# Sample tokens' high and low parts side by side in the product with w_o

## The chip, the cores and the metric

The kernel runs on one core of a Trainium2 chip. The metric is the device time of one execution in microseconds (us). Before the change three executions took 1328.44, 1323.58 and 1322.95 us, median 1323.58.

The engines are TensorE (PE in the rows; PEld is its weight load), VectorE (DVE), ScalarE (ACT), GpSimd (POOL) and SyncE (SP), which here issues the large transfers. Each runs its own program in order, and they wait for each other through semaphores.

## The reference

One layer of a decoder on 320 tokens, of which 256 are a prompt and 64 are "sample" tokens (8 sequences of 8). What matters here:

```
proj = x @ w_in + b_in                  # u, v | p | q | three gates
h = sig(g_A)*A + sig(g_B)*B + sig(g_M)*M     # three branches, 1024 channels
x = LN1(ALPHA * x + h @ w_o)            # w_o is 1024 x 1024   <- the change is here
logits = x @ w_r + b_r                  # router, top 4 of 32 experts
x = LN2(ALPHA * x + MoE(x))             # per expert w1 1024 x 2048, w2 1024 x 1024
```

Everything is float32. The 32 experts' weights are 12.58 MB each.

## The kernel before

**Stages.** The head (0 to about 373 us) computes everything up to the router and the slot of every token in its experts; then come 16 pairs of experts, in which the weights stream through six large buffers (`big`, 2 MB each, and one `spare`); then the last normalisation. SP loads a big buffer as soon as TensorE has finished with it, so the stream of transfers starts again when TensorE begins the first expert.

**Products in the head.** A float32 product is made from three products of a rounded format (fp32r): a value is split into a high part (rounded) and a low part (the rest), and high·high + low·high + high·low is summed in PSUM. For the weights, ScalarE makes the high part (`high`, a copy into `w_hi`, two buffers in turn) and then GpSimd makes the low part in place of the loaded slot (`lows`, L541, `ring_lo`), both 128 x 2048 elements. A new `w_hi` is written only when TensorE has finished with the one two keys before it (`last_use`).

**The product with w_o** (`to_tokens`, L1352 to 1375). Tokens are the stationary side: 128 x 128 blocks of h transposed (`hT_hi`, `hT_lo`), of 128, 128 and 64 columns for token tiles 0, 1 and 2. The weights stream in slots of 256 columns, w_o in four of them (s = 0 to 3). The order is written out in `TOKEN_ORDER`: (0,0) (0,1) (0,2) (1,0) (1,1) (2,0) (2,1) (2,2) (3,0) (3,1), as (slot, token tile). Tile 2, the samples, takes two slots at once into one PSUM bank: 2 x 3 x 8 = 48 matmuls with 64 stationary columns. PSUM has eight banks, used in the order of `head_tiles`.

**Behind it.** VectorE adds each result to ALPHA times x (L1134), takes statistics (L1142), and where a token tile is complete it goes through the normalisation: mean and variance (L841, L842), root on ScalarE (L637), reciprocal and shift (L854, L855), then VectorE normalises the left half of the row (`normal_left`, L847) and ScalarE the right half (`normal_right`, L643). This goes in the order (2, 0, 1) of token tiles. ScalarE then copies the row into `x_hi` (`halve`, L755). GpSimd makes `x_lo` for token tile 2 (L598); it waits for `halve(2)` and for TensorE's last matmul with w_o. TensorE transposes the rows (x1T, L1604), copies go out of PSUM (L398), and the router product follows (L1331). Between them stand matmuls whose result nobody reads (`keep_clock`, L1592): 4 before the router product of tile 2, 9 before `rank`. Once, after (0,0), VectorE also splits the expert bias `b1x` into three bf16 parts (`three_parts`, L1101 to 1103).

Of the kernel before, what the change touches and what calls it, by code (L numbers as in the profile page):

```python
# [16 lines left out]
F32 = mybir.dt.float32  # L17
F32R = mybir.dt.float32r
BF16 = mybir.dt.bfloat16
I32 = mybir.dt.int32  # L20
ALU = mybir.AluOpType
# [3 lines left out]
P = 128  # L25
D = 1024
KD = D // P
SEQ, NB, LS = 256, 8, 8
T = SEQ + NB * LS
# [68 lines left out]
SPLITS = [key for key in SLOTS if key[0] not in ("mem", "kc", "vc")]  # L98
# [10 lines left out]
def build(nc, a, o):  # L109

    ctx = ExitStack()
    with ctx:
        def sem(name):
            return ctx.enter_context(nc.semaphore(name))
# [10 lines left out]
        def at(name, shape, off, dt=F32):  # L125
            return nc.alloc_sbuf_tensor_at(name, shape, dt, offset=off)

        def small(name, shape, dt=F32):
# [18 lines left out]
        x = at("x", [P, 3, D], rX)  # L147
# [11 lines left out]
        hT_hi = at("hT_hi", [P, KD, T], rC, F32R)  # L159
# [7 lines left out]
        rE = region(23040)  # L167
# [7 lines left out]
        ext = [at(f"ext{i}", [P, PG, EXT], rE + 7296 * i) for i in range(3)]  # L175
        b2x = at("b2x", [3 * NE, D], rE + 8192)
        x_hi = at("x_hi", [P, 3, D], rE, F32R)
        ln2 = at("ln2", [P, 2, D], rE + 12288)
        b2s = at("b2s", [3 * NE, D], rE + 20480, BF16)
        rF = region(10240)  # L180
# [18 lines left out]
        hT_lo = at("hT_lo", [P, KD, T], rJ, F32R)  # L199
# [77 lines left out]
        w_high, w_low, x_high, mem_high, a_high, a_low, o_high, yb_high, h_high, h_low = (sem(n) for n in (  # L277
            "w_high", "w_low", "x_high", "mem_high", "a_high", "a_low", "o_high", "yb_high", "h_high", "h_low"))

        gb1_in, ones_ready, wr_ready, rt_bias = (sem(n) for n in ("gb1_in", "ones_ready", "wr_ready", "rt_bias"))  # L280
        v_norm, wsT_ready, a_ready = (sem(n) for n in ("v_norm", "wsT_ready", "a_ready"))
        var_ready, std_ready, rstd_ready = sem("var_ready"), sem("std_ready"), sem("rstd_ready")
        sm_max, sm_done, qmask_ready, d_ready, h_added = (sem(n) for n in (
# [21 lines left out]
        def bank(*key):  # L305
            return ps[:, TILES[key] % 8, :]

        def full(*key):

            return bank_full[TILES[key] % 8], TILES[key] // 8 + 1  # L310

        def fills(*key):
            return bank_full[TILES[key] % 8], 1

        def frees(*key):
            return bank_free[TILES[key] % 8], 1

        def copied(*key):

            return bank_free[TILES[key] % 8], TILES[key] // 8 + 1  # L320
# [7 lines left out]
        def parts(*key, k=KD):  # L328

            hi = w_hi[:, SPLITS.index(key) % 2, :]  # L330
            lo = ring_lo[:, SLOTS[key] % HR, :]
            return [v.rearrange("p (k n) -> p k n", k=k) for v in (hi, lo)]
# [276 lines left out]
        def _(act):  # L609
# [13 lines left out]
            def high_after(*key):  # L623

                high(*SPLITS[SPLITS.index(key) + 2])
# [66 lines left out]
            for h in range(HEADS):  # L692
                act.wait_ge(sm_max, h + 1)
                for lt in range(2):
                    j = 2 * h + lt
                    ins = act.activation(Pp[:, h, lt, :], bank("sc", h)[:, lt * MEM:(lt + 1) * MEM], ACT.Exp,
                                         bias=nmx[:, j:j + 1], scale=SCALE, accum_out=ssum[:, j:j + 1])
# [39 lines left out]
            for gk, wk, first in (("gB", "wb", KD), ("gM", "wm", 2 * KD)):  # L737
                for i in range(2):
# [6 lines left out]
                            act.wait_ge(h_added, KD + c + 1)  # L745
                            act.copy(hT_hi[:, c, :], hT[:, c, :]).then_inc(h_high, 1)
                    high_after(wk, i)
            for i in range(2):
                high_after("wo", i)
            def halve(tt):  # L750

                r = slice(0, ROWS[tt])
# [76 lines left out]
        def _(dve):  # L829
            n = [0]  # L830
# [51 lines left out]
            for g, w in enumerate(WINDOWS):  # L882
                ins = dve.tensor_scalar(ratio[:, g, :], pos_f[:, :], float(w), None, ALU.min)
# [10 lines left out]
            for nth, tt in enumerate(TILE_ORDER):  # L894
                r = slice(0, ROWS[tt])
# [4 lines left out]
            for nth, tt in enumerate(TILE_ORDER):  # L900
                r = slice(0, ROWS[tt])
                for h in range(2):
                    dve.wait_ge(*copied("vt", tt, h))
                    ins = dve.bn_stats(stats[r, tt, h, :], vn[r, tt, HALF * h:HALF * h + HALF])
# [91 lines left out]
            for h in range(HEADS):  # L996
                dve.wait_ge(*copied("sc", h))
                link(dve.reciprocal(rsum[:, 2 * h:2 * h + 2], ssum[:, 2 * h:2 * h + 2]))
                for lt in range(2):
                    ins = dve.tensor_scalar(Pp[:, h, lt, :], Pp[:, h, lt, :], rsum[:, 2 * h + lt:2 * h + lt + 1],  # L1000
                                            None, ALU.mult)
# [33 lines left out]
            for i in range(2):  # L1035
                dve.wait_ge(*full("so", i))
                cols = slice(SEQ + 32 * i, SEQ + 32 * i + 32)
# [20 lines left out]
            for step, out in enumerate((e1, e2, e1, e2)):  # L1058
                w = 1 << step
# [3 lines left out]
            for g in range(PG):  # L1063
                s = (e1, e2)[g % 2][:, g, HIST:2 * HIST + 1]
# [64 lines left out]
            for s, tt in TOKEN_ORDER:  # L1129
                out = bank("wo", s, tt)  # L1130
                r, n_slots = slice(0, ROWS[tt]), 2 if tt == 2 else 1
                dve.wait_ge(*full("wo", s, tt))
                cols = slice(256 * s, 256 * (s + n_slots))
                dve.scalar_tensor_tensor(out=x[r, tt, cols], in0=x[r, tt, cols], scalar=ALPHA,  # L1134
                                         in1=out[r, 0:256 * n_slots], op0=ALU.mult, op1=ALU.add)\
                   .then_inc(*frees("wo", s, tt))
                if (s, tt) == (0, 0):
                    dve.wait_ge(b1_in, 48)
                    three_parts(b1s, b1x).then_inc(ebias_ready, 1)
                dve.wait_ge(*copied("wo", s, tt))  # L1140
                for j in range(n_slots):
                    ins = dve.bn_stats(stats[r, tt, s + j, :], x[r, tt, 256 * (s + j):256 * (s + j + 1)])  # L1142
                if s + n_slots == 4:
                    nth = TILE_ORDER.index(tt)
                    link(ins)
                    moments(tt, 4, 4 + nth)
                    inverse(tt, 4 + nth)
                    normal_left(tt).then_inc(x1_left, 1)
# [171 lines left out]
        def _(pe):  # L1320
# [32 lines left out]
            def to_tokens(kind, srcT, high, low):  # L1353


                def product(out, tokens, s, k, step, **flags):

                    w = parts(kind, s)
                    src, w = ((srcT[0], w[0]), (srcT[1], w[0]), (srcT[0], w[1]))[step]
                    return pe.matmul(out, src[:, k, tokens], w[:, k, :], **flags)  # L1360

                for s, tt in TOKEN_ORDER:
                    out = opens(kind, s, tt)
                    ss = (s,) if tt < 2 else (s, s + 1)
                    tokens = slice(P * tt, P * tt + ROWS[tt])
                    for j, sj in enumerate(ss):
                        order = [(step, k) for step in range(3) for k in range(KD)]
                        if (s, tt) == (0, 0):
                            order = [(step, k) for step in (0, 2, 1) for k in range(KD - 1)]
                            order += [(step, KD - 1) for step in (0, 2, 1)]  # L1370
                        for n, (step, k) in enumerate(order):
                            if k == 0:
                                pe.wait_ge(w_high if step < 2 else w_low, SPLITS.index((kind, sj)) + 1)
                            if (s, tt) == (0, 0):
                                pe.wait_ge((high, low, high)[step], k + 1)
                            ins = product(out[0:ROWS[tt], 256 * j:256 * j + 256], tokens, sj, k, step,
                                          start=(n == 0), stop=(n == len(order) - 1))
                    ins.then_inc(*fills(kind, s, tt))

            xT, aT, ybT, oT, hT_parts = (xT_hi, xT_lo), (aT_hi, aT_lo), (ybT_hi, ybT_lo), (oT_hi, oT_lo), (hT_hi, hT_lo)  # L1380
# [417 lines left out]
```

## Time and profile before

| | us |
|---|---|
| median of three executions | 1323.58 |
| the profiled execution | 1323.05 |
| its span, first to last instruction | 1320.9 |
| TensorE busy | 1266.2 (96%) |
| VectorE busy | 436.7 (33%) |
| ScalarE busy | 273.7 (21%) |
| GpSimd busy | 213.0 (16%) |
| product with w_o on TensorE | about 314.7 to 352.1 |
| first expert matmul | 373.0 |

The 2.2 us between the profiled execution and its span lie before its first and after its last instruction. Starts in a timeline are microseconds from the start of the span. A group of merged rows has the start of its first instruction and the time until its last one ends. The idle time in square brackets is that of the engine just before the row, with what ended it.

### The profile page before, as it was taken

The page shows a single profiled execution, that of the slowest core. Times are in us where ns is not written, and L with a number is a line of the kernel's source. Part 1 is how long each engine was busy: PE and PEld are TensorE (multiplying, and loading weights), DVE is VectorE, ACT ScalarE, POOL GpSimd, SP SyncE. Part 2 cuts the span into 40 slices and gives each one's busy share as a digit, 9 for nine tenths or more (in the row PEclk, how much of TensorE's full clock was granted, in tenths as well). Part 3 has the DMA queues.
Part 4 walks back from the last instruction along what each step waited for, and adds up shares of the span by engine and source line. Part 5 has one row for each costly group of instructions (what it writes and reads, how often), then busy time and mean ns, then how long its engine had stood idle before and what let it go on. Part 6 is the DMA issues. An engine that isn't in the chain of part 4 may idle for free.

```text
span 1320.9 us, 16137 instructions
## 1 busy us (share of the span) xinstructions
PE 1266.2 (96%) x6478; PEld 656.3 (50%) x6478; DVE 436.7 (33%) x794; ACT 273.7 (21%) x457; POOL 213.0 (16%) x94
## 2 busy tenths in 40 slices
PE   7999899999999999999999999999999999999994
PEld 7989799998943333333333333333333333333331
DVE  3553492386841221322222231212212221221225
ACT  3434433333321010111101011110101111010112
POOL 5665077755400000000000000000000000000001
PEclk9999999999999999999999999999999999999997
DMA  9554676644759999999999999999999999999991
GB/s 320 183 168 136 224 228 192 195 160 166 306 237 420 427 428 429 428 429 429 429 428 428 429 429 428 429 429 426 429 428 429 429 429 429 427 428 429 429 393 41
DMA packets 76731, 464.82 MB, mean 352 GB/s; under 512 B 5105, under 2 KB 43557, under 8 KB 52016
## 3 DMA queue, kind: packets, MB, share of 16 engines
q1 hardware_dynamic: 75104, 459.18, 85.3%
q0 software_dynamic: 1520, 5.12, 1.3%
q8 instruction: 26, 0.43, 0.1%
q14 instruction: 9, 0.07, 0.0%
q10 hardware_dynamic: 72, 0.03, 0.0%
HBM read 461.52 MB, written 2.90 MB: 352 GB/s over the span
## 4 chain that ended last, share of the span: by engine, by line
PE 76%; DMA 15%; ACT 4%; DVE 2%; POOL 1%; issue 1%; SPq 0%; ACTq 0%; DVEq 0%
PE ps L1687 28%; PE ps L1349 16%; DMA big<-in_w 14%; PE ps L1730 13%; PE ps L1660 6%; PE ps L1331 4%; PE ps L1360 2%; ACT xg L782 2%; PE ps L1641 2%; POOL ring_lo L541 1%; ACT actT L796 1%; PE ps L1436 1%; PE ps L1455 1%; ACT w_hi L621 1%; PE ps L1682 1%
## 5 line engine op out<-in xcount | busy, mean ns | idle before, releaser
L1687 PE MATMUL ps<-big,xg 128*64 128x512 f32 x2048 | 463.0, 596 | 9.6 <-DMA big<-in_w 9.3
L1687 PEld LDWEIGHTS ps<-big,xg 128*64 128x64 f32 x2048 | 139.9, 136 | 296.8 <-issue 272.0
L541 POOL TENSOR_TENSOR ring_lo<-ring,w_hi 128x2048 fp32r<-128x2048 f32 x39 | 186.5, 4789 | 111.8 <-ACT w_hi L621 111.7
L1730 PE MATMUL ps<-big,actT 128*64 128x512 f32 x768 | 173.5, 601 | 7.2 <-ACT actT L796 5.2
L593 POOL TENSOR_TENSOR yacc<-yacc,ln 128x512 f32<-128x512 f32 x2 | 2.9, 1462 | 954.2 <-ACT yacc L643 954.2
L791 ACT ACTIVATE sg<-gm 128x512 f32<-128x512 f32 x32 | 20.2, 631 | 519.7 <-DVE gm L1247 519.7
L1247 DVE TENSOR_SCALAR gm<-ps 128x512 f32<-128x512 f32 x32 | 22.1, 692 | 293.6 <-PE ps L1687 293.6
L1730 PEld LDWEIGHTS ps<-big,actT 128*64 128x64 f32 x768 | 52.6, 138 | 115.3 <-issue 92.7
L1218 DVE TENSOR_TENSOR yacc<-ps,yacc 128x512 f32<-128x512 f32 (+1 forms) x90 | 61.9, 688 | 144.8 <-PE ps L1660 144.5
L1211 DVE COPY ypair<-ps 64x512 f32<-64x512 f32 x32 | 22.2, 694 | 258.8 <-PE ps L1730 258.8
L1660 PE MATMUL ps<-ypair,pickT 128*128 128x512 f32 (+1 forms) x180 | 96.5, 631 | 0.0
L621 ACT CAST w_hi<-ring 128x2048 fp32r<-128x2048 f32 x39 | 74.0, 1900 | 44.8 <-PE ps L1349 28.6
L1349 PE MATMUL ps<-xT_hi,w_hi 128*128 128x320 f32 x384 | 65.7, 314 | 2.0 <-DVE w_hi L868 2.0
L799 ACT COPY ypair<-ps 64x512 f32<-64x512 f32 x32 | 18.5, 578 | 231.7 <-PE ps L1730 231.7
L1349 PE MATMUL ps<-xT_hi,ring_lo 128*128 128x320 f32 x384 | 64.4, 310 | 2.1 <-POOL ring_lo L541 2.1
L1349 PE MATMUL ps<-xT_lo,w_hi 128*128 128x320 f32 x384 | 65.0, 312 | 0.0
L1349 PEld LDWEIGHTS ps<-xT_hi,w_hi 128*128 128x128 f32 x384 | 59.1, 191 | 2.3 <-issue 2.1
L1349 PEld LDWEIGHTS ps<-xT_hi,ring_lo 128*128 128x128 f32 x384 | 58.2, 188 | 2.9 <-POOL ring_lo L541 2.9
L1349 PEld LDWEIGHTS ps<-xT_lo,w_hi 128*128 128x128 f32 x384 | 59.3, 191 | 0.0
L1730 PE MATMUL ps<-spare,actT 128*64 128x512 f32 x256 | 57.6, 592 | 0.0
L1660 PEld LDWEIGHTS ps<-ypair,pickT 128*128 128x128 f32 (+1 forms) x180 | 24.8, 170 | 62.9 <-issue 62.9
L782 ACT ACTIVATE xg<-ps,gb 128x128 f32<-128x128 f32 x136 | 51.0, 456 | 3.0
(286 smaller groups left out, 1165.9 us busy)
## 6 DMA issues: line engine op xcount, KB each, us to landing
big<-in_w SPq DMA_DIRECT2D x176, 2048.0 KB, 21.3
spare<-in_w SPq DMA_DIRECT2D x16, 2048.0 KB, 22.3
ring<-in_w_in SPq DMA_DIRECT2D x24, 1024.0 KB, 6.2
ring<-in_cache_mem_k SPq DMA_DIRECT2D x4, 1024.0 KB, 5.4
ring<-in_cache_mem_v SPq DMA_DIRECT2D x4, 1024.0 KB, 6.6
ring<-in_w_a_out SPq DMA_DIRECT2D x4, 1024.0 KB, 9.8
ring<-in_w_o SPq DMA_DIRECT2D x4, 1024.0 KB, 4.9
ring<-in_w_mk SPq DMA_DIRECT2D x2, 1024.0 KB, 5.2
```

Of the source, the lines that this page charges most:

```text
L541: pool.tensor_tensor(ring_lo[:, SLOTS[key] % HR, :], slot(*key), w_hi[:, SPLITS.index(key) % 2, :].bitcast(F32), ALU.subtract)\
L621: act.copy(w_hi[:, i % 2, :], slot(*key)).then_inc(w_high, 1)
L782: ins = act.activation(xg[:, k, :, :].rearrange("p e c -> p (e c)"), ps[:, XG + h, P * (k % 4):P * (k % 4) + P], ACT.Identity, bias=gb1[:, ...
L1211: dve.tensor_copy(ypair[row:row + CAP, HALF:D], ps[CAP:2 * CAP, YB, :]).then_inc(y_right_out, 1)
L1218: dve.tensor_tensor(y, ps[0:ROWS[tt], O0 + t % 2, :], y, ALU.add).then_inc(part_added, 1)
L1331: ins = pe.matmul(out, lhsT, rhs, start=(k == 0), stop=(k == last))
L1349: ins = pe.matmul(out, w[:, k, cols], rhs[x_part][:, k, :], start=(step + k == 0), stop=(step == 2 and k == nk - 1))
L1360: return pe.matmul(out, src[:, k, tokens], w[:, k, :], **flags)
L1641: ins = pe.transpose(ps[:, XG + h, P * k:P * k + P], every_other, ident[:, :])
L1660: pe.matmul(ps[0:ROWS[tt], O0 + t % 2, :], pickT[:, P * tt:P * tt + ROWS[tt]], ypair[:, 512 * dh:512 * dh + 512], start=True, stop=True).t ...
L1687: ins = pe.matmul(ps[CAP * hh:CAP * hh + CAP, b, :], xg[:, k, par, :], big[:, w1_big, SLOT * kk + 512 * p:SLOT * kk + 512 * p + 512], star ...
L1730: ins = pe.matmul(ps[CAP * dh:CAP * dh + CAP, YB, :], actT[:, kk, j, :], w[:, kk, 512 * dh:512 * dh + 512], start=False, stop=(j == 1 and ...
```

## The change

For the sample tokens of w_o's product, ScalarE first copies the high and low parts side by side into `h2` (128 x 8 x 2 x 64). TensorE then has 128 stationary columns, high and low, against the weights' high part: 8 matmuls in place of 16 for each slot. The low part of the weights is multiplied by the high part of h in 8 matmuls with 64 columns, as before. So rows 0 to 63 of the bank hold high·high + high·low, and rows 64 to 127 hold low·high. ScalarE moves the rows 64 to 127 to SBUF (`move_lows`, tile `wo_lows`, 64 x 512), and VectorE adds them in an instruction of its own after the one of L1134. The waits for both parts of a slot's weights now stand ahead of that slot's matmuls.

```
+        h2 = at("h2", [P, KD, 2, 64], rE, F32R)
+        wo_lows = at("wo_lows", [64, 512], rE + 4096)
...
-            for i in range(2):
-                high_after("wo", i)
+            act.wait_ge(h_high, KD)
+            act.copy(h2[:, :, 0, :], hT_hi[:, :, 2 * P:T].bitcast(F32)).then_inc(h2_ready, 1)
+            act.wait_ge(h_low, KD)
+            act.copy(h2[:, :, 1, :], hT_lo[:, :, 2 * P:T].bitcast(F32)).then_inc(h2_ready, 1)
+
+            def move_lows(s):
+
+                act.wait_ge(*full("wo", s, 2))
+                if s == 2:
+                    act.wait_ge(*copied("wo", 0, 2))
+                act.copy(wo_lows[:, :], bank("wo", s, 2)[64:P, :]).then_inc(lows_moved, 1)
+
+            high_after("wo", 0)
+            move_lows(0)
+            high_after("wo", 1)
+            move_lows(2)
...
-                   .then_inc(*frees("wo", s, tt))
+                   .then_inc(*((lows_added, 1) if tt == 2 else frees("wo", s, tt)))
+                if tt == 2:
+                    dve.wait_ge(lows_added, s // 2 + 1)
+                    dve.wait_ge(lows_moved, s // 2 + 1)
+                    dve.tensor_tensor(x[r, tt, cols], x[r, tt, cols], wo_lows[:, :], ALU.add)\
+                       .then_inc(*frees("wo", s, tt))
...
-                    for j, sj in enumerate(ss):
+                    for j, sj in enumerate(ss if tt < 2 else ()):
...
+                    for j, sj in enumerate(ss if tt == 2 else ()):
+                        pe.wait_ge(h2_ready, 2)
+                        pe.wait_ge(w_high, SPLITS.index((kind, sj)) + 1)
+                        pe.wait_ge(w_low, SPLITS.index((kind, sj)) + 1)
+                        w, cols = parts(kind, sj), slice(256 * j, 256 * j + 256)
+                        for k in range(KD):
+                            both = h2[:, k, :, :].rearrange("p i t -> p (i t)")
+                            ins = pe.matmul(out[:, cols], both, w[0][:, k, :], start=(k == 0), stop=(k == KD - 1))
+                            if k == 0:
+                                for kk in range(KD):
+                                    pe.matmul(out[0:64, cols], h2[:, kk, 0, :], w[1][:, kk, :], start=False,
+                                              stop=False)
```

On TensorE, for token tile 2 with slots 0 and 1, before:

```order
L1360 MATMUL ps<-w_hi,hT_hi 64x256 x8
L1360 MATMUL ps<-w_hi,hT_lo 64x256 x8
L1360 MATMUL ps<-ring_lo,hT_hi 64x256 x8
L1360 MATMUL ps<-w_hi,hT_hi 64x256 x8
L1360 MATMUL ps<-w_hi,hT_lo 64x256 x8
L1360 MATMUL ps<-ring_lo,hT_hi 64x256 x8
```

The same place now (`h_88` is the tile h2):

```order
L1407 MATMUL ps<-w_hi,h_88 128x256
L1410 MATMUL ps<-ring_lo,h_88 64x256 x8
L1407 MATMUL ps<-w_hi,h_88 128x256 x8
L1410 MATMUL ps<-ring_lo,h_88 64x256 x8
L1407 MATMUL ps<-w_hi,h_88 128x256 x7
```

Of 48 matmuls 32 are left, and those that read `ring_lo` of the second slot stand right at that slot's start; they were its last third.

On VectorE, after the bias has been split (the cast with 96 rows is the end of `three_parts`), now:

```order
L1120 CAST b1s<-b1x 96x2048
L1164 BN_STATS stats<-x 128x6
L1151 SCALAR_TENSOR_TENSOR x<-x,ps 128x256
L1164 BN_STATS stats<-x 128x6
L1151 SCALAR_TENSOR_TENSOR x<-x,ps 64x512
L1157 TENSOR_TENSOR x<-x,wo_lows 64x512
L1164 BN_STATS stats<-x 64x6 x2
L1151 SCALAR_TENSOR_TENSOR x<-x,ps 128x256
```

The row of L1157 is new, here and once more after the second result of token tile 2; every other row was there in this order.

On ScalarE, from the last part of h on, now:

```order
L749 CAST hT_hi<-hT 128x320 x4
L624 CAST w_hi<-ring 128x2048
L752 CAST h_88<-hT_hi 128x8x64
L754 CAST h_88<-hT_lo 128x8x64
L624 CAST w_hi<-ring 128x2048
L761 COPY wo_lows<-ps 64x512
L624 CAST w_hi<-ring 128x2048
L761 COPY wo_lows<-ps 64x512
L640 ACT_TABLE_LOAD
L640 ACTIVATE rstd<-rstd 64x1
```

The four rows of L752, L754 and L761 are new; before, the table load stood right behind the third CAST of w_hi.

## Rows read from the trace of the kernel before

**Rows 1.** The page: shares of the chain that ended last, by engine.
```profile
PE 76%; DMA 15%; ACT 4%; DVE 2%; POOL 1%; issue 1%; SPq 0%; ACTq 0%; DVEq 0%
```

**Rows 2.** Windows: start:end, length, busy of each engine, clock, DMA share, GB/s.
```profile
365.00:373.00 8.00, 7.04 (x40) 4.51 (x39) 1.66 (x10) 2.73 (x7) 0.00 (x0) 1.00 0.00 0
...
446.00:505.00 59.00, 58.53 (x254) 20.48 (x253) 15.02 (x31) 8.69 (x18) 0.00 (x0) 1.00 1.01 428
```

**Rows 3.** The chain in order of time: start, us, what; 330 to 352 us.
```profile
330.95 5.85 POOL ring_lo L541
...
336.84 15.30 PE ps L1360 x128
```

**Rows 4.** Timeline of TensorE: start, us, engine, line, operation; 323 to 365 us.
```profile
323.25 1.08 PE L1360 MATMUL ps<-w_hi,hT_hi 128*64 128x256 f32 x8
...
328.70 1.12 PE L1360 MATMUL ps<-w_hi,hT_hi 128*128 128x256 f32 x8
...
340.77 1.08 PE L1360 MATMUL ps<-w_hi,hT_hi 128*64 128x256 f32 x8
...
346.22 1.12 PE L1360 MATMUL ps<-w_hi,hT_hi 128*128 128x256 f32 x8
...
352.07 2.33 PE L1604 MATMUL ps<-ident,x 64*128 64x64 f32 x16
354.23 1.06 PE L1592 MATMUL ps<-ident 128*128 128x128 f32 x8
...
356.27 1.22 PE L1604 MATMUL ps<-ident,x 128*128 128x128 f32 x8
357.33 3.66 PE L1331 MATMUL ps<-wr_g,x1T 128*128 128x32 f32 x32
360.82 3.88 PE L1592 MATMUL ps<-ident 128*128 128x128 f32 x18
```

**Rows 5.** Timelines of GpSimd (first four) and ScalarE, 310 to 369 us.
```profile
310.09 4.88 POOL L541 TENSOR_TENSOR ring_lo<-ring,w_hi 128x2048 fp32r<-128x2048 f32 x1 [2.84 <-ACT w_hi L621]
321.28 5.32 POOL L541 TENSOR_TENSOR ring_lo<-ring,w_hi 128x2048 fp32r<-128x2048 f32 x1 [6.31 <-ACT w_hi L621]
330.95 11.41 POOL L541 TENSOR_TENSOR ring_lo<-ring,w_hi 128x2048 fp32r<-128x2048 f32 x2 [4.35 <-ACT w_hi L621]
352.29 2.36 POOL L598 TENSOR_TENSOR x_lo<-x,x_hi 64x1024 fp32r<-64x1024 f32 x1 [9.93 <-PE ps L1360]
...
319.30 1.90 ACT L621 CAST w_hi<-ring 128x2048 fp32r<-128x2048 f32 x1
...
349.96 1.05 ACT L755 CAST x_hi<-x 64x1024 fp32r<-64x1024 f32 x1
...
368.97 0.59 ACT L776 COPY xrow<-ps 128x512 f32<-128x512 f32 x1 [9.91 <-PE ps L1331]
```

**Rows 6.** Timeline of VectorE, 310 to 355 us.
```profile
310.39 4.92 DVE L1107 TENSOR_TENSOR hT_lo<-hT,hT_hi 128x320 fp32r<-128x320 f32 x1
...
338.90 0.66 DVE L1134 SCALAR_TENSOR_TENSOR x<-x,ps 64x512 f32<-64x512 f32 x1
339.60 0.74 DVE L1142 BATCH_NORM_STATS2 stats<-x 64x6 f32<-64x256 f32 x2
...
346.42 0.68 DVE L1134 SCALAR_TENSOR_TENSOR x<-x,ps 64x512 f32<-64x512 f32 x1 [2.95 <-PE ps L1360]
...
351.47 0.54 DVE L847 TENSOR_SCALAR x<-x,mv,rstd 128x512 f32<-128x512 f32 x1
352.18 0.42 DVE L1134 SCALAR_TENSOR_TENSOR x<-x,ps 128x256 f32<-128x256 f32 x1 [0.17 <-PE ps L1360]
...
354.14 0.79 DVE L847 TENSOR_SCALAR x<-x,mv,rstd 128x512 f32<-128x512 f32 x1
```

**Rows 7.** Windows, columns as in rows 2: the granted clock behind the product.
```profile
357.00:365.00 8.00, 8.00 (x62) 7.90 (x60) 6.15 (x20) 1.53 (x2) 0.00 (x0) 0.79 0.85 363
...
361.00:362.00 1.00, 1.00 (x6) 1.00 (x6) 0.87 (x5) 0.00 (x0) 0.00 (x0) 0.50 0.86 360
```

More of the change, by code:

```diff
@@ L280, in build @@
         gb1_in, ones_ready, wr_ready, rt_bias = (sem(n) for n in ("gb1_in", "ones_ready", "wr_ready", "rt_bias"))
+        h2_ready, lows_moved, lows_added = (sem(n) for n in ("h2_ready", "lows_moved", "lows_added"))
         v_norm, wsT_ready, a_ready = (sem(n) for n in ("v_norm", "wsT_ready", "a_ready"))
```

## The prediction, made before the changed kernel was run

> **What bounds the kernel now.** I read the chain of waits first, then windows of the experts' stage, then the timeline of each engine around w_o's product. Overall TensorE holds three quarters of the chain [rows 1]. In the experts' stage the transfers run without a pause, while just before it, from 365 to 373 us, nothing is moved at all [rows 2]: the weights' stream restarts when TensorE gives back the first big buffer. So a microsecond won or lost by TensorE before the first expert, at 373 us, moves the start of that stream, and with it the end, by a microsecond. The question is only when TensorE gets there.
>
> Around the change the chain does not run on TensorE alone: from 330.95 to 336.80 it is GpSimd's low part of w_o slot 2 that TensorE waits for, and then 15.30 us of matmuls without a gap to 352.1 [rows 3].
>
> **The arithmetic on TensorE.** A sample tile takes 328.70 - 323.25 = 5.45 us for 48 matmuls, 0.1135 each; the 128-column ones take (352.07 - 346.22)/48 = 0.122 [rows 4]. After the change a tile has 2 x (8 x 0.122 + 8 x 0.1135) = 3.77 us, so 1.7 us less, twice: 3.4 us. The switch between 64 and 128 columns I cost at nothing: it happens at 323.25 and 328.70 with no idle time in brackets [rows 4].
>
> First tile, (0,2): nothing is won. Its second slot used to need the low part of slot 1 only in its last third; now it needs it at once, at 323.25 + 1.9 = 325.1. GpSimd finishes it at 321.28 + 5.32 = 326.6 [rows 5]. TensorE waits 1.5 us of the 1.7. What is left, 0.2 us, starts the high part of slot 2 earlier, but GpSimd's next low part cannot end earlier: the first of the two of 11.41 us took 5.85 [rows 3], against 4.88 and less for others [rows 5], because VectorE's bias split holds it up by about a microsecond, and that split began after (0,0), ahead of everything the change touches. So TensorE goes on at 336.84, as now.
>
> Second tile, (2,2), 340.77: slot 3's low part is ready at 330.95 + 11.41 = 342.36 [rows 5], and now needed at 340.77 + 1.9 = 342.7. No wait; TensorE ends w_o's product 1.7 us earlier, at 350.4. `h2` is ready in time: ScalarE's cast ends at 321.2, and two copies of 512 elements, each near the 0.59 of a 128x512 copy and certainly under the 1.05 of 1024 elements [rows 5], end at 322.4 (323.3 at the outside), against a need at 323.25. The two moves of 64x512 (0.6 each) and the table load for the root, which now follows the second move, fall into time in which ScalarE waits for the product and then for VectorE's statistics, some 3 us from 344.6 on; if the copies into `h2` were at their outer bound they would cost 0.1.
>
> **VectorE, where I see the loss.** The added instruction reads two tensors from SBUF. The trace has such an instruction running into GpSimd's low-part subtraction: hT_lo, started at 310.39, took 4.92 us and ended at 315.31, 0.34 after GpSimd's 310.09 + 4.88 = 314.97. It has 320 elements, and the 512 of L847 at 351.47 take 0.54. Statistics and the L1134 adds, with one operand in SBUF, run at their usual 0.7 beside GpSimd [rows 5, 6]. This is how the Trainium skill has it ("SBUF — State Buffer", section "Who interferes with whom"): a VectorE instruction with two SBUF inputs and a GpSimd one that reads SBUF exclude each other for the whole instruction, whoever comes second waits. By a mere sharing of bandwidth the new add would take 0.7 to 1.4 us; by that rule several.
>
> The new add of (0,2) can start at 339.60, where the statistics start now [rows 6], while GpSimd works on slot 3 until 342.36. It ends at 342.36 + 0.55 = 342.9. Everything behind it on VectorE, four tiles' adds and statistics, moves by 3.35 us. There were 2.95 us of idle time ahead of 346.42 [rows 6], so the L1134 add of (2,2) begins at 346.75, 0.33 later than now although its matmuls are 1.7 earlier. Its own extra add costs 0.7 (as the 0.66 and 0.68 of the 64x512 ones), GpSimd being idle by then: the normalisation of tile 2 is 1.05 us late. `halve(2)` on ScalarE goes from 349.96 + 1.05 = 351.0 to 352.1.
>
> Next is a race. GpSimd's x_lo (2.36 us) starts at 352.29 now, released by TensorE's last matmul [rows 5]; `normal_left(0)`, at 351.47, is over by then [rows 6]. After the change TensorE's end is at 350.4 and `halve(2)` releases x_lo, at 352.15; `normal_left(0)` comes at 352.5, because its root stands behind `halve(2)` on ScalarE. It works on SBUF in 0.54 us for 512 elements, less than the 0.66 of the L1134 add, and the one copy that overlapped GpSimd, at 354.14, took 0.79 [rows 6]. I take that as the same exclusion: it ends at 352.15 + 2.36 + 0.35 = 354.9, not 353.1. Bounds: 0 and 1.8 us; I take 1.8, by the 0.79 row.
>
> TensorE: the transposes of tile 0 need that half, so 354.9 to 355.4; then 1.0 of keep_clock, 1.05 of router, and the transposes of tile 1 at 357.5, where they are at 356.27 now [rows 4]. Tile 1's own half is ready about 357.3 (354.8 + 354.93 - 352.18, less the 0.25 by which that row was long). So the chain is late by 1.2 us, and nothing behind it has room.
>
> **The clock.** TensorE would stand almost idle from 351.5 to 354.9. The granted clock fell to 0.50 (1.2 of 2.4 GHz) at 361, after 3.5 us of 128x32 matmuls, and 0.79 over 8 us makes 3.4 us at the half level [rows 4, 7]; keep_clock's matmuls then took 3.72/18 = 0.207 against 0.99/8 = 0.124 [rows 4]. After the change there is a longer thin stretch, from 350.4 to 355.4. I expect one such fall more: worth 0 where it lies in the idle time, 1.7 (half of 3.4) where it lies on the transposes and router matmuls. I take 1.0, the middle, since no row places it.
>
> **The sum.** -3.4 (matmuls) +1.5 (waiting for slot 1) +0.2 (bias split) = -1.7 at the end of w_o; +1.2 instead of -1.7 at 356.27 by VectorE; +1.0 by the clock: 2.2 us slower. On the profiled execution (1320.9 of span and 2.15 around it, 1323.05) that is 1325.2; on the median of the runs, which is 0.5 higher, 1325.8. I say 1325.5. 0.5% of the time, 6.6 us, is about what a measurement of this kernel can tell from no change; on that scale this is "the same".
>
> **Rivals.**
> A. VectorE is not held up (the adds take 0.7 and share). For it: only one such overlap is on these rows, and it was with 128 partitions. Then the 0.7 of the first add fits in the 2.95 of idle time, the second puts the normalisation 0.7 behind the matmuls, within the slack of TensorE's transposes, and the gain at the end of w_o comes through: 1323.05 - 1.7 = 1321.4, or 1321.9 by the median. Faster than before.
> B. All 3.4 us come through: needs besides that the slot-1 low part in time for 325.1, against rows 5. 1319.7.
> C. Only the first hold happens; GpSimd's x_lo does not stop `normal_left(0)`. Then its half is there at 353.1, and TensorE's transposes of tile 1 start at 356.1, 0.15 earlier than now: 1322.9 to 1323.4.
> D. The clock does not come back until the nine keep_clock matmuls: the 6.6 us of TensorE work from the transposes to the end of the router run at half speed, some 7 us more, 1331 to 1332. Decides if the four keep_clock matmuls are too few to lift it. Against: at 361 to 364 the same kind of matmuls did.
> E. The split does not do what it says (64 and 128 columns alternate at a cost, 4 switches a tile): no row shows one, at most 0.1 each: +0.4.
>
> [...]
>
> **Chances.** Forecast (both holds, the clock costing 0 to 1.7) 0.60, by itself 1323.8 to 1327.5; C 0.12; A 0.12; B 0.02; D 0.09; E or something unseen 0.05. The range 1321.8 to 1328.2 takes in the forecast, C and part of A. Slower by over 0.5% is about half of D, 0.05; faster by over 0.5%, below 1317, 0.01; within 0.94.
>
> **What would show it.** In the profile after: TensorE idle about 1.5 us in the middle of (0,2), released by GpSimd; (2,2) in about 3.8 us without a wait; the first new VectorE add 3.3 us long and ending with GpSimd's low part, the second 0.7; `normal_left(0)` about 2.4 us long; x_lo released by ScalarE; TensorE idle about 3 us among the transposes; a half-level clock somewhere in 353 to 360; the first expert matmul at 375. If the first add takes 0.7 us, VectorE's part is wrong and the time falls to A; if the first expert matmul moves and the end does not, the first paragraph is.

## The result, and the profile after

The changed kernel takes 1331.82 us (median of four executions, 1330.12 to 1333.23); the kernel before, with one more execution, 1323.49 (1322.95 to 1328.44). The ratio is 1.0044, 95% interval 1.0026 to 1.0062: 8 us by the medians, 6 us by the ratio, 2 us forecast. The small set flatters the kernel before. In the three later sessions in which it ran 29 to 31 times its median was 1326.06 to 1326.38, with single executions between 1322.8 and 1330.3, and the changed kernel in one of them had 1330.39: ratio 1.0034 (1.0020 to 1.0048), which is 4 to 5 us. The loss is clear of the noise in both.

The page after, the chain by engine, to be read against [rows 1]:

```profile
PE 72%; DMA 17%; DVE 5%; ACT 4%; issue 1%; POOL 1%; SPq 0%; ACTq 0%; DVEq 0%
```

VectorE's share has gone from 2% to 5% and TensorE's has fallen. The timeline of TensorE after, from the first matmuls with w_o to the first expert:

```profile
318.14 0.83 PE L1382 MATMUL ps<-w_hi,hT_hi 128*128 128x256 f32 x5
...
356.39 1.19 PE L1638 MATMUL ps<-ident,x 64*128 64x64 f32 x8 [3.19 <-DVE x L864]
360.63 1.96 PE L1638 MATMUL ps<-ident,x 128*128 128x128 f32 x8 [3.05 <-DVE x L864]
362.38 1.92 PE L1626 MATMUL ps<-ident 128*128 128x128 f32 x8
364.23 1.65 PE L1353 MATMUL ps<-wr_g,x1T 128*64 128x32 f32 x16
365.80 1.22 PE L1638 MATMUL ps<-ident,x 128*128 128x128 f32 x8
366.86 3.66 PE L1353 MATMUL ps<-wr_g,x1T 128*128 128x32 f32 x32
...
383.17 7.09 PE L1721 MATMUL ps<-big,xg 128*64 128x512 f32 x32 [0.31 <-ACT xg L799]
```

Where [rows 4] had no gap between product and transposes, TensorE now waits twice for VectorE's normal_left, 3.19 and 3.05 us, and eight transposes or keep_clock matmuls take 1.9 us where they took 1.1 to 1.2. The first expert matmul is at 383.2, 10.2 later than before; the span grew by 9.7. Of the 10.2, 3.5 were there before w_o's product began (318.1 instead of 314.7), in code that the change does not touch. Windows of the same execution say why:

```profile
78.00:86.00 8.00, 6.54 (x32) 6.57 (x33) 1.68 (x3) 0.04 (x1) 8.00 (x3) 0.57 0.43 137
321.00:324.00 3.00, 2.44 (x11) 2.44 (x12) 2.31 (x7) 2.08 (x3) 0.00 (x0) 0.51 0.97 415
...
355.00:360.00 5.00, 1.19 (x8) 1.03 (x8) 4.16 (x11) 3.64 (x7) 2.14 (x1) 0.52 1.00 429
360.00:365.00 5.00, 4.37 (x24) 4.18 (x24) 3.68 (x10) 1.96 (x3) 0.20 (x1) 0.50 1.01 433
```

The granted clock (third from the right) stood near its half level for most of 78 to 86, again at 321 to 324, behind two waits of 1.26 and 0.95 us for the last parts of h, and from 355.2 to 365.4 (and once more from 375.7 to 379.1). Only the last two lie behind the change; whether the first two are luck is what a second profile of each kernel had to tell.

VectorE after, from the bias split on:

```profile
325.62 4.79 DVE L1118 CAST b1s<-b1x 64x2048 bf16<-64x2048 f32 x1
330.45 2.29 DVE L1119 TENSOR_TENSOR b1x<-b1x,b1s 64x2048 f32<-64x2048 f32 x1
...
334.02 6.69 DVE L1119 TENSOR_TENSOR b1x<-b1x,b1s 32x2048 f32<-32x2048 f32 x1
340.75 5.52 DVE L1120 CAST b1s<-b1x 96x2048 bf16<-96x2048 f32 x1
...
348.00 0.68 DVE L1157 TENSOR_TENSOR x<-x,wo_lows 64x512 f32<-64x512 f32 x1
...
358.25 2.24 DVE L864 TENSOR_SCALAR x<-x,mv,rstd 128x512 f32<-128x512 f32 x1
```

and GpSimd:

```profile
324.72 4.61 POOL L544 TENSOR_TENSOR ring_lo<-ring,w_hi 128x2048 fp32r<-128x2048 f32 x1 [6.30 <-ACT w_hi L624]
333.95 4.62 POOL L544 TENSOR_TENSOR ring_lo<-ring,w_hi 128x2048 fp32r<-128x2048 f32 x1 [4.62 <-ACT w_hi L624]
339.72 5.47 POOL L544 TENSOR_TENSOR ring_lo<-ring,w_hi 128x2048 fp32r<-128x2048 f32 x1 [1.15 <-ACT w_hi L624]
357.86 2.34 POOL L601 TENSOR_TENSOR x_lo<-x,x_hi 64x1024 fp32r<-64x1024 f32 x1 [12.68 <-ACT x_hi L772]
```

The forecast hold of normal_left by x_lo is there: 2.24 us instead of the 0.54 of [rows 6], ending at 360.49, 0.29 after x_lo's 360.20, and x_lo is released by ScalarE. The first new add was not held in this execution, because a third party had moved: tile (0,0) ended late, by the half-level stretch at 321, the bias split's first CAST (325.62) came behind the start of GpSimd's low part of slot 1 (324.72) instead of ahead of it, and the split's second subtraction (334.02) came just behind the start of the low part of slot 2 (333.95) and took 6.69 us, where its like took 2.28 in the kernel before. The split took 20.6 us instead of 17.0 and ended at 346.3, when GpSimd was done (345.2). The backlog also delayed the rows of tile 2, hence the wait of 3.19 us ahead of their transposes.

### The profile page after: what moved, and what is told of

Its sections match the earlier page's. It is cut to its first block, busy times and chain, and to the rows that moved or that the text cites. A ratio compares the mean times of both kernels' runs of the same rounds, so it can differ in the third digit from the quotient of the medians.

```text
span 1330.6 us, 16086 instructions
## 1 busy us (share of the span) xinstructions
PE 1267.6 (95%) x6446; PEld 657.9 (49%) x6446; DVE 442.6 (33%) x796; ACT 276.8 (21%) x461; POOL 211.0 (16%) x94
## 4 chain that ended last, share of the span: by engine, by line
PE 72%; DMA 17%; DVE 5%; ACT 4%; issue 1%; POOL 1%; SPq 0%; ACTq 0%; DVEq 0%
PE ps L1721 27%; DMA big<-in_w 16%; PE ps L1371 16%; PE ps L1764 12%; PE ps L1694 6%; PE ps L1353 4%; ACT xg L799 2%; PE ps L1675 2%; PE ps L1470 1%; ACT actT L813 1%; PE ps L1489 1%; POOL ring_lo L544 1%; DVE b1x L1119 1%; DMA ring<-in_w_in 1%; PE ps L1716 1%
```

## Experiments

Each time is a median over 7 to 12 executions, beside 17 to 31 of the kernel before on the same chip (29 to 31 but for the last). Single executions of one kernel spread over 5 to 12 us here, and the longer ones have the lower mean clock (kernel before, in the session of the add from PSUM: 0.990 to 0.992 near 1323.5 us, 0.985 to 0.987 near 1328.5). Experiments of one session are compared by their medians; between sessions, and chips, the ratios with their intervals carry the comparisons. A difference of 0.001 in the ratio is 1.3 us.

**The kernel before again, and the changed kernel again.** No edit in either.

> The kernel before, unchanged: a second profile of it, to see what differs between two profiles of one kernel. In the two profiles so far the product with w_o starts at 314.7 us before and at 318.1 after, 3.4 us apart, and nothing that the change touches lies ahead of it; the granted clock was at the half level from 78.7 to 85.5 us in the one and not in the other. Theory L (the half-level stretches fall at other places in each execution, by luck): this profile has the half level at other places than 361 to 364 us, and w_o may start up to 3.4 us later; time 1322.5 to 1328.5, ratio to before 1.000. Theory S (they are fixed by the program): half level again at 361 to 364 and at 391.5 to 395, w_o at 314.7.

> The changed kernel, unchanged: a second profile and its time on the chip on which the next ones run. Both theories: 1330 to 1333, ratio 1.004 to 1.007. Theory L: the stretches ahead of 320 us are others than 78.7 to 85.5 and 321.0 to 324.5, and if the latter is missing, VectorE's bias split starts ahead of GpSimd's low part of slot 1 as it did before, ends 13 us after tile (0,0) instead of 21, and the first new add is held for about 3 us by the low part of slot 3. Theory S: the same stretches, the split ends 21 us after tile (0,0). In both normal_left of tile 0 takes about 2.3 us, held by x_lo on GpSimd, and TensorE idles over 2 us ahead of it.

Measured: before again 1325.78, ratio 0.9999 (0.9988 to 1.0010); changed again 1330.39, ratio 1.0034 (1.0020 to 1.0048). Theory L holds. In the second profile of the kernel before, the half level lay at 12 to 15, at 319 to 323 and from 367 to 377, and the first expert matmul was at 375.65, where the first profile had it at 372.99:

```profile
353.00:376.00 23.00, 21.73 (x142) 17.06 (x143) 11.02 (x39) 7.28 (x15) 2.15 (x1) 0.80 0.49 194
```

This profile also shows that the order of CAST and low part can flip in the kernel before, and that the flip alone costs nothing:

```profile
321.14 5.37 DVE L1101 CAST b1s<-b1x 64x2048 bf16<-64x2048 f32 x1
...
332.00 4.89 POOL L541 TENSOR_TENSOR ring_lo<-ring,w_hi 128x2048 fp32r<-128x2048 f32 x1 [6.56 <-ACT w_hi L621]
```

The CAST came behind GpSimd's start at 320.85 and was held. But the low part of slot 2 started 10.9 us after the CAST, when the second subtraction was nearly over (330.12 to 332.40), and the split took 16.8 us. In the first profile of the changed kernel it started 8.3 us after the CAST. Some 1.7 of the 2.5 us between the two are TensorE's saving on (0,2), which lets ScalarE write the next `w_hi` earlier. The split of 20.6 us is in three of the nine profiles of versions with the new matmuls and the split in its old place (the first, that of x_lo later, that of 13 unread matmuls), and in none of the three of the kernel before in that place.

The second profile of the changed kernel is the one to read, for from 16 to 353 us nothing ran at half level: w_o starts at 314.4, about as before, and the split takes 16.9 us (17, not the 13 of the expectation, is its length in the kernel before as well). VectorE:

```profile
339.30 3.29 DVE L1157 TENSOR_TENSOR x<-x,wo_lows 64x512 f32<-64x512 f32 x1
...
346.42 0.66 DVE L1151 SCALAR_TENSOR_TENSOR x<-x,ps 64x512 f32<-64x512 f32 x1
347.12 0.68 DVE L1157 TENSOR_TENSOR x<-x,wo_lows 64x512 f32<-64x512 f32 x1
...
352.16 2.24 DVE L864 TENSOR_SCALAR x<-x,mv,rstd 128x512 f32<-128x512 f32 x1
```

GpSimd in it:

```profile
330.64 11.40 POOL L544 TENSOR_TENSOR ring_lo<-ring,w_hi 128x2048 fp32r<-128x2048 f32 x2 [4.35 <-ACT w_hi L624]
351.78 2.34 POOL L601 TENSOR_TENSOR x_lo<-x,x_hi 64x1024 fp32r<-64x1024 f32 x1 [9.73 <-ACT x_hi L772]
```

and TensorE:

```profile
326.44 0.36 PE L1407 MATMUL ps<-w_hi,h 128*128 128x256 f32 x1 [1.42 <-POOL ring_lo L544]
...
350.31 1.14 PE L1638 MATMUL ps<-ident,x 64*128 64x64 f32 x8 [0.17 <-DVE x L864]
354.55 1.95 PE L1638 MATMUL ps<-ident,x 128*128 128x128 f32 x8 [3.09 <-DVE x L864]
...
361.76 6.87 PE L1353 MATMUL ps<-wr_g,x1T 128*128 128x32 f32 x32
...
382.67 2.79 PE L1721 MATMUL ps<-big,xg 128*64 128x512 f32 x12 [0.30 <-ACT xg L799]
```

Every step up to 354.6 is as forecast: the wait for slot 1 1.42 us; the first add held, 3.29 us, until 0.55 us after GpSimd's 342.04; the second 0.68; normal_left 2.24; the transposes of tile 0 at 354.55 (forecast 354.9 from a start 0.3 later). What follows was not: the windows show the clock at half for all of these 23 us (finer windows: from 353.6 to 377.5).

```profile
354.00:377.00 23.00, 21.79 (x111) 21.15 (x112) 11.39 (x40) 3.48 (x5) 0.11 (x1) 0.50 0.34 145
```

The 32 narrow router matmuls take 6.87 us instead of 3.66. From the transposes of tile 0 to the first expert it is 28.1 us. In the first profile it was 22.5: there the same kernel's clock was back at full at 365.4, amid the same sequence of matmuls. How long the half level lasts differs that much between two executions of one program.

**x_lo later.** GpSimd waits for all three left halves:

```
             pool.wait_ge(x_halved, 1)
+            pool.wait_ge(x1_left, 3)
             pool.wait_ge(*full(*last_use("wo", 3)))
```

> The changed kernel with GpSimd's x_lo of tile 2 started only when VectorE has normalised the left half of all three tiles, so that it cannot hold normal_left. Theory V (what is lost is VectorE's lateness: holds and backlog): normal_left of tile 0 takes 0.54 instead of 2.24, everything behind it comes 1.7 us earlier, time 1.5 to 2 us under the changed kernel. Theory C (what is lost is TensorE's half-level clock between 355 and 365, TensorE being nearly idle there): the idle time is cut from about 6 to 4.5 us, the half level stays, 0.5 to 1 us under the changed kernel by the work that is then still slow.

Measured: 1326.51, ratio 1.0000 (0.9987 to 1.0013), 3.9 us under the changed kernel, more than either theory gave. normal_left of tile 0, in its profile:

```profile
355.27 0.54 DVE L865 TENSOR_SCALAR x<-x,mv,rstd 128x512 f32<-128x512 f32 x1
```

Removing one hold of 1.7 us took away the whole loss. The other 2 us I put down to the clock, TensorE's idle time ahead of tile 0's transposes being 1.34 instead of 3.05 us; that is argued, not shown. The profile agrees: behind the product the half level lasted from 352.2 to 359.1, 6.8 us, against 10.2 and 23.9 in the two profiles of the changed kernel.

**Filling the idle time.** Unread matmuls ahead of the wait, VectorE and its waits unchanged. First 20 for tile 2 and 20 for tile 0, then 13 and at last 8 for tile 0 alone:

```
                 if key[0] == "x1T":
+                    if key == ("x1T", 0, 0):
+                        keep_clock(out, 8)
                     pe.wait_ge((x1_left, x1_right)[key[2]], nth)
```

> The changed kernel with 20 more matmuls whose result nobody reads (128x128, about 2.5 us) ahead of the wait for the rows of token tile 2 and again of tile 0, where TensorE stood idle for 3.2 and 3.05 us. Theory C: the granted clock stays at full between 355 and 365, and the transposes, the router and the four keep_clock matmuls take 5.2 us less half of the stretch, some 3 to 4 us won. Theory V: VectorE's order is untouched, TensorE waits as long for it, and only the work behind the last wait gets faster: 0 to 2 us won.

> The changed kernel with 13 unread matmuls ahead of the wait for the rows of token tile 0, about 3.0 us by the 0.23 each that the 20 of the last experiment took (those 20 stood in the way, this does not). Theory C (the half-level clock behind the wait costs the time): the transposes of tile 0, the four keep_clock matmuls and the router run at the full level, 2 to 4 us under the changed kernel, 1326 to 1328. Theory V (VectorE's lateness alone): the wait for normal_left of tile 0 ends where it did, and only chance moves the clock: within 1 us of the changed kernel.

> The changed kernel with 8 unread matmuls (1.9 us at the full clock, 3.3 at half) ahead of the wait for the rows of token tile 0, which fit into that wait at either level, where the 13 of e5 overran it by up to 2.4 us when the clock was already at half. VectorE and the waits stay as they are. Theory C: the changed kernel's extra time is in part the half-level clock, which filling the wait avoids: median 1325 to 1328, ratio to before 0.999 to 1.001, without e5's group of slow executions near 1334. Theory V: nothing but chance, 1329 to 1332, ratio 1.003 to 1.0045.

Measured: with 20 and 20, 1330.52, ratio 1.0045 (1.0026 to 1.0064). That experiment was badly sized: I had counted 2.5 us for 20, and they took 4.6, so that the transposes of tile 0 came at 360.1 instead of 354.6. The clock stayed at full until 367 (windows) and the first expert came 19.7 us behind those transposes instead of 28.1, and the two cancelled. With 13, 1326.13, ratio 1.0016 (0.9997 to 1.0036), but in two groups: eight executions from 1323.5 to 1327.7 and four from 1333.8 to 1335.0. Its profile fell in the long group (1334.66) and has the split of 20.6 us: TensorE waited 3.20 us ahead of tile 2's transposes, the clock fell at 355.0 in that wait, where no unread matmuls stood, and the 13 ran at half level and ended 2 us behind normal_left. With 8, 1325.94, ratio 1.0010 (0.9995 to 1.0026), nine of twelve between 1323.3 and 1326.9 and three near 1331.4; a smaller group of long ones, not none. Its profile, VectorE:

```profile
355.49 2.24 DVE L864 TENSOR_SCALAR x<-x,mv,rstd 128x512 f32<-128x512 f32 x1
```

TensorE:

```profile
354.72 2.05 PE L1626 MATMUL ps<-ident 128*128 128x128 f32 x16
357.79 1.22 PE L1640 MATMUL ps<-ident,x 128*128 128x128 f32 x8 [1.02 <-DVE x L864]
...
361.94 3.66 PE L1353 MATMUL ps<-wr_g,x1T 128*128 128x32 f32 x32
...
376.77 7.09 PE L1723 MATMUL ps<-big,xg 128*64 128x512 f32 x32 [0.30 <-ACT xg L799]
```

and its windows:

```profile
350.00:377.00 27.00, 24.23 (x188) 20.80 (x189) 17.76 (x55) 10.07 (x20) 2.34 (x1) 1.00 0.55 221
```

The hold is as long as before (2.24), and the wait still ends with VectorE, but the clock is at full throughout and it is 19.0 us from the transposes to the first expert, 9.1 less. In this profile the split took 15.7 us and there was no long wait ahead of tile 2. Adding work whose result nobody reads made the kernel 4.4 us faster by the medians of two sessions and 3.2 us by the ratios (1.0034 to 1.0010), whose intervals just overlap. So theory C holds for some part of the loss, by its size perhaps half or more, and theory V alone does not; how large the part is, these times do not fix.

**Without the adds.** VectorE's two instructions of L1157 and their waits left out.

> The changed kernel without VectorE's two new additions: the product of the low part of the samples' h with w_o is computed and moved to SBUF, and not added. Theory V: without the first add VectorE is on time again, x_lo starts behind normal_left of tile 0, and the 1.7 us of TensorE's second tile come through: 1.5 to 2 us under the kernel before, 1324.5 where before has 1326.4, so 6 us under the changed kernel. Theory C alone (the smaller amount of matmul work lets the clock fall): the clock still falls in most executions, 0 to 2 us under the changed kernel.

Measured: 1322.19, ratio 0.9984 (0.9967 to 1.0001): 8.2 us under the changed kernel by the medians of two sessions, 6.6 by the ratios, and 2 to 4 under the kernel before. The two adds, 1.4 us of instructions, are the whole loss, and TensorE's saving is real behind them. This does not divide the loss between theories V and C, for without the adds TensorE has no idle time ahead of its transposes either. In its profile w_o starts at 314.2, 0.4 earlier than in [rows 4]'s execution, and its product ends without a wait behind it:

```profile
350.46 2.32 PE L1633 MATMUL ps<-ident,x 64*128 64x64 f32 x16
```

1.6 us ahead of the 352.07 of [rows 4], of which 0.4 is the earlier start, on an execution with a half-level stretch of 3.4 us at 319 to 322.

**The bias split earlier.** `three_parts(b1s, b1x)` between channels 3 and 4 of the last branch, in the changed kernel and in the kernel before:

```
+                    if (g, c) == ("gM", 4):
+                        h_lower(3)
+                        dve.wait_ge(b1_in, 48)
+                        three_parts(b1s, b1x).then_inc(ebias_ready, 1)
...
-                if (s, tt) == (0, 0):
-                    dve.wait_ge(b1_in, 48)
-                    three_parts(b1s, b1x).then_inc(ebias_ready, 1)
```

> The changed kernel with VectorE's split of the expert bias moved from behind tile (0,0) to between channels 3 and 4 of the last branch (about 296 us), where VectorE was idle for 13 us. Theory V: each result of w_o's product is then taken as it comes, the first new add meets no backlog, and normal_left of tile 0 comes ahead of x_lo or a little in it: 4 to 7 us under the changed kernel. Against it: the split may now hold GpSimd's low parts near 300 us, each of which TensorE waits for, up to 2 us. Theory C: no change in what TensorE does between 350 and 365 but for less waiting: 1 to 3 us.

> The kernel before with the same move of the bias split, to have the price of the new matmuls without VectorE's backlog in the way. VectorE had no part in the chain behind w_o's product there; GpSimd's low part of slot 2 took 5.85 us instead of 4.6 and TensorE waited 0.3 us for it: 0 to 1 us under the kernel before. If both theories are right on the change, e7 is 1.7 to 3.5 us under this one.

Measured: 1327.17, ratio 1.0006 (0.9993 to 1.0018), and 1329.27, ratio 1.0031 (1.0016 to 1.0046). On the kernel before the move costs 3 to 4 us, not the 0 to 1 gained that I expected, and the changed kernel gains 3.7 us by the ratios, where 4 to 7 were expected: GpSimd's low part that starts near 301 us is now held, and TensorE waits 2.8 us for it instead of 0.9.

```profile
307.34 2.50 PE L1350 MATMUL ps<-xT_hi,ring_lo 128*128 128x320 f32 x8 [2.82 <-POOL ring_lo L541]
```

With that cost in both, the changed kernel is the faster by 2.1 us (3.3 by the ratios), about the 1.7 of one tile. Its first new add meets GpSimd all the same, and is held 4.17 us, but with no backlog behind it this is made up before (2,2):

```profile
335.65 4.17 DVE L1161 TENSOR_TENSOR x<-x,wo_lows 64x512 f32<-64x512 f32 x1 [2.35 <-ACT wo_lows L761]
...
353.66 0.54 DVE L864 TENSOR_SCALAR x<-x,mv,rstd 128x512 f32<-128x512 f32 x1
```

**The add straight from PSUM.** One SBUF input instead of two, and no move by ScalarE:

```
-                    dve.wait_ge(lows_moved, s // 2 + 1)
-                    dve.tensor_tensor(x[r, tt, cols], x[r, tt, cols], wo_lows[:, :], ALU.add)\
+                    dve.tensor_tensor(x[r, tt, cols], x[r, tt, cols], out[64:P, :], ALU.add)\
```

> The changed kernel with VectorE's new addition taking rows 64 to 127 straight from PSUM, so that it has one input in SBUF, and without ScalarE's two moves. Theory V (the loss is the hold by GpSimd): the add takes 0.7 us beside GpSimd, VectorE is on time for (2,2), and the time is near that of the kernel without adds (1322.2) plus up to 0.7 for each add that is not hidden: 1322 to 1324 where before has 1326. x_lo and normal_left of tile 0 then come within 0.2 us of each other; in executions in which x_lo is first, 1.5 us more. Rival (the loss is two more VectorE instructions in the chain, held or not): within 1 us of the changed kernel, 1329 to 1331.

> As e9, and x_lo of tile 2 started only when VectorE has normalised all three left halves. Theory V: no hold is left behind the product; 1322 to 1323.5, 0 to 1.5 us under e9 and 3 to 4 us (0.25%) under the kernel before. If the wait for x_lo itself cost time (it is needed before the first gather), e9 would be the faster.

> The kernel before with the same later x_lo, as a control for e3 and e10. There normal_left of tile 0 ends before x_lo starts, and only that of tile 1 was 0.25 us long; TensorE does not wait for it. Theory V: within 0.5 us of before, ratio 0.9995 to 1.0005. If x_lo's later start were a gain by itself (e3 won 3.9 us with it), this would be 2 to 4 us under before.

Measured: 1321.33, ratio 0.9975 (0.9956 to 0.9993); with x_lo late as well 1325.30, ratio 0.9994 (0.9976 to 1.0012); the control, the kernel before with x_lo late, 1324.86, ratio 0.9994 (0.9980 to 1.0008). The first is a version that beats both kernels, the one by 3 to 5 us, the other by 9 by the medians of two sessions and 8 by the ratios; the rival in its expectation, 1329 to 1331, is out. The second should have been no worse, and its two groups (six executions from 1320.5 to 1323.0, six from 1327.6 to 1328.3) span nearly the same values as the first one's; at this spread twelve executions do not separate it from the first. The control shows no gain from x_lo's later start where VectorE is on time (0.9980 to 1.0008), so that the 3.9 us won with it above came with the hold. The add in the first one's profile (1326.65, of its longer executions), GpSimd and VectorE:

```profile
340.38 5.18 POOL L544 TENSOR_TENSOR ring_lo<-ring,w_hi 128x2048 fp32r<-128x2048 f32 x1 [0.39 <-ACT w_hi L624]
...
342.81 0.69 DVE L1154 TENSOR_TENSOR x<-x,ps 64x512 f32<-64x512 f32 x1
```

and in the second one's, VectorE:

```profile
339.11 0.69 DVE L1155 TENSOR_TENSOR x<-x,ps 64x512 f32<-64x512 f32 x1
...
344.24 0.68 DVE L1150 SCALAR_TENSOR_TENSOR x<-x,ps 64x512 f32<-64x512 f32 x1 [0.42 <-PE ps L1405]
...
350.02 0.54 DVE L863 TENSOR_SCALAR x<-x,mv,rstd 128x512 f32<-128x512 f32 x1
```

GpSimd:

```profile
330.46 11.41 POOL L544 TENSOR_TENSOR ring_lo<-ring,w_hi 128x2048 fp32r<-128x2048 f32 x2 [4.35 <-ACT w_hi L625]
```

TensorE:

```profile
349.89 2.33 PE L1636 MATMUL ps<-ident,x 64*128 64x64 f32 x16
...
371.50 7.09 PE L1719 MATMUL ps<-big,xg 128*64 128x512 f32 x32 [0.30 <-ACT xg L798]
```

The same addition, in the middle of the same GpSimd instruction, takes 0.69 instead of 3.29 us; VectorE waits for TensorE at (2,2) again, and TensorE waits for nobody.

## Why the prediction was wrong

The sign, the places and the order of events were right; the size was not, and the measured 1331.82 lies outside the range, at the value of rival D, to which I gave 0.09. That it lies just there is luck in part. D's mechanism, a half level up to the keep_clock matmuls ahead of `rank`, is in the second profile (353.6 to 377.5, even beyond them), but not in the first, where the clock was back at 365.4 and the time is as long for other reasons, given below.

- **The arithmetic on TensorE**: right. One tile hides its saving in the wait for slot 1 (forecast 1.5, measured 1.42), the other ends 1.7 us earlier; the two runs with the split earlier give 2.1 to 3.3 for it.
- **VectorE, the first hold**: right in the second profile, 3.29 us against 3.3, and in the 8-matmul one. In the first profile it was replaced by something worse that I had not seen: the order of the bias split and the low part of slot 1 hangs on 0.4 us (320.92 against 321.28 in the kernel before), and when a half-level stretch delays (0,0) it can flip. The flip is in the kernel before as well and costs nothing there; with the earlier low part of slot 2, GpSimd then holds up the split three times instead of twice, 3.7 us more. "Ahead of everything the change touches" was right of the split's start, not of its length.
- **VectorE, the second hold**: right, 2.24 us, and x_lo later, in the changed kernel and in the kernel before, shows that it is this hold that costs.
- **The clock**: the failed step. I took 1.0 us for "one such fall more", capped at 1.7. The fall I had read in [rows 7] came ahead of nine keep_clock matmuls, and I gave it their length wherever it would lie. What the runs showed in its place: behind the product the clock was at half for 10.2 us in the first profile and 23.9 in the second, through the transposes and router matmuls, not 3.4. Against the 19.0 us from tile 0's transposes to the first expert at full clock that cost 22.5 - 19.0 = 3.5 us and 28.1 - 19.0 = 9.1 us. Filling the idle time won 3.2 us by the ratios, 4.4 by the medians, on average over executions, against 1.0.
- **The sum**: 1.2 by VectorE and 3.2 by the clock make 4.4 (5.6 with the medians' 4.4), where 4.0 was measured over twelve executions and 8.3 over four. The terms are not independent, since taking away the hold alone won 3.9. How they divide on average stays open. In the first profile it can be read: the first expert came at 383.2, forecast 375.2. Of the 8.0 us, 3.5 lay ahead of w_o's product, 2.3 between its start and tile 0's transposes (42.5 us, forecast 40.2), where the longer split is, and 2.2 behind them (22.5, forecast 20.3), by the clock.
- **The base**: the profiled execution of before, 1323.05, had only one half-level stretch ahead of the experts. It was a lucky one, 3 us under what that kernel later showed as its median. About half of the 6 us between forecast and result is this. Rival E's price, at most 0.1 us a switch, would be 0.8 us for two tiles of four switches, not 0.4; (2,2) took 3.75 us in the second profile (340.48 to 344.23), forecast 3.77, so the switches cost nothing.
- The Trainium skill's rule on the shared port ("SBUF — State Buffer", section "Who interferes with whom") is borne out: 3.29 against 0.69 us with one operand moved to PSUM. On the clock, the Trainium skill ("TensorE: Matmul & The Clock Gate", section "HAM oscillation — how this bites in real kernels") warns of an idle wait that makes the next stretch of work start slow each time; the traces here agree in part. In the second profile of the changed kernel the clock fell at 353.6, within the wait of 3.09 us ahead of 354.55, and the work behind it ran at half. But in [rows 7] it fell at 361 with TensorE busy throughout.

## What to carry to other kernels

Where an addition of two SBUF operands on VectorE can meet a long GpSimd instruction, read one operand from PSUM, or place it where GpSimd is idle; the price is not the add's 0.7 us but what stands queued behind it. When TensorE gets an idle wait ahead of narrow matmuls, its price can be the wait plus the slow clock behind it, and a few unread matmuls that fit into the wait can be worth about as much as shortening it (3.2 to 4.4 us here, against 3.9). Take two or three profiles of the kernel before a forecast of a few microseconds: the first one's luck is in every term.

## What the runs showed of the hardware

- The half-level stretches lay at 361 and 391 us in one execution of the kernel before and at 12, 319 and 367 in another; with the same program the time spread over 7 us (1322.8 to 1330.3).
- In the second profile of the changed kernel TensorE was busy 21.79 of 23 us on transposes, unread matmuls and the router's, and the clock stayed at half; it came back at 377.5, amid the 512-column matmuls. In the first profile it came back at 365.4, ahead of them, on the same sequence.
- An addition of two SBUF operands (64x512) that starts within GpSimd's subtraction ended 0.53 to 0.55 us after it (4.17 and 3.29 us instead of 0.68); normal_left, with one tensor in SBUF and SBUF output, was held by x_lo too (2.24 instead of 0.54).
- VectorE can take its second operand from PSUM rows 64 to 127 while the first and the result are rows 0 to 63 in SBUF, 0.69 us for 512 columns.
